# A two-layer decoder trunk on one core: mixer placed on more ticks, order of key scores, gathers and last sums changed

**Trace summary.** How to read it: one execution, slowest core, us unless ns; L and a number is a source line. 1 busy time by engine, 2 the same in 40 slices (tenths; PEclk the granted TensorE clock), 3 DMA queues, 4 the chain that set the end, 5 groups by cost and what they waited for, 6 DMA issues and landing times.

```text
span 1945.9 us, 19701 instructions
## 1 busy us (share of the span) xinstructions
PE 1599.4 (82%) x5142; PEld 785.3 (40%) x5142; DVE 1354.0 (70%) x3704; ACT 381.1 (20%) x1192; POOL 1140.7 (59%) x1085
## 2 busy tenths in 40 slices
PE   7998688899896768898887669899978777777776
PEld 3553634454353423444435343345434443222222
DVE  1431477878777776787866777787877687777753
ACT  2321121322120121132212112132212112111111
POOL 2000266565657777555666776656656777777773
PEclk9999889899998989999998889999998998999999
DMA  9667599999999999999999999999999999999996
GB/s 352 226 197 252 219 413 411 407 404 370 413 411 388 410 400 399 410 408 411 381 412 390 407 411 411 387 403 412 400 411 410 389 375 412 409 409 409 409 409 260
DMA packets 211848, 740.25 MB, mean 380 GB/s; under 512 B 21800, under 2 KB 34692, under 8 KB 211736
## 3 DMA queue, kind: packets, MB, share of 16 engines
q0 software_dynamic: 147984, 537.42, 69.8%
q1 hardware_dynamic: 63752, 201.56, 27.0%
HBM read 737.85 MB, written 1.05 MB: 380 GB/s over the span
## 4 chain that ended last, share of the span: by engine, by line
PE 37%; DMA 27%; DVE 18%; issue 10%; POOL 6%; ACT 2%; POOLq 0%; DVEq 0%; SPq 0%; ACTq 0%
DMA rows<-in_peer_u_dram,gidx 24%; PE acc L844 13%; PE pmm L562 12%; POOL rows L1160 6%; DVE rows L1550 6%; PE pmm L822 5%; DVE x L1576 3%; PE pmm L598 1%; PE psc L622 1%; DMA rows<-in_peer_v_dram,gidx 1%; PE paux L550 1%; PE ppo L646 1%; PE ppo L637 1%; DMA wring<-in_peer_w_q_dram 1%; DMA wring<-in_w_in_dram 1%
## 5 line engine op out<-in xcount | busy, mean ns | idle before, releaser
L844 PE MATMUL acc<-rows,diag 128*128 128x512 f32 x1568 | 797.2, 643 | 235.1 <-ACT diag L1115 145.7
L1160 POOL DMA_INDIRECT rows<-in_peer_u_dram,gidx x512 | 555.9, 1086 | 380.6 <-DVE x L1576 184.6
L1160 POOL DMA_INDIRECT rows<-in_peer_v_dram,gidx x512 | 558.9, 1092 | 208.0 <-issue 145.5
L1550 DVE CUSTOM_DVE_ANT_0 rows<-rows,hn 128x1024 f32<-128x1024 f32 x388 | 474.6, 1224 | 179.4 <-DMA rows<-in_peer_u_dram,gidx 172.6
L844 PEld LDWEIGHTS acc<-rows,diag 128*128 128x128 f32 x1568 | 297.1, 203 | 640.8 <-issue 418.9
L562 PE MATMUL pmm<-wring,hT 128*128 128x512 f32 x1024 | 506.1, 615 | 13.2 <-DMA wring<-in_w_in_dram 9.8
L562 PEld LDWEIGHTS pmm<-wring,hT 128*128 128x128 f32 x1024 | 191.6, 199 | 208.0 <-issue 188.9
L1115 ACT ACTIVATE diag<-ident,wv 128x128 f32<-128x128 f32 x392 | 145.8, 392 | 343.6 <-DVE wv L1569 340.7
L1550 DVE CUSTOM_DVE_ANT_0 rows<-rows,pmm 128x1024 f32<-128x1024 f32 x124 | 151.4, 1221 | 84.0 <-DMA rows<-in_peer_u_dram,gidx 82.2
L1576 DVE SCALAR_TENSOR_TENSOR x<-rows,wv,x 128x1024 f32<-128x1024 f32 x120 | 154.3, 1286 | 0.1
L822 PEld LDWEIGHTS pmm<-hT,wring 128*128 128x128 f32 x1024 | 126.1, 199 | 31.3 <-issue 16.9
(11 more groups left out here) (249 smaller groups left out, 1215.9 us busy)
## 6 DMA issues: line engine op xcount, KB each, us to landing
wring<-in_w_in_dram SPq DMA_DIRECT2D x96, 1024.0 KB, 9.5
wring<-in_peer_w_q_dram SPq DMA_DIRECT2D x32, 1024.0 KB, 10.0
wring<-in_w_in_dram SPq DMA_DIRECT2D x16, 1040.0 KB, 9.3
wring<-in_w_out_dram SPq DMA_DIRECT2D x16, 1024.0 KB, 9.1
wring<-in_nsa_w_v_dram SPq DMA_DIRECT2D x8, 1024.0 KB, 30.8
rows<-in_peer_u_dram,gidx POOLq DMA_INDIRECT x512, 10.6
rows<-in_peer_v_dram,gidx POOLq DMA_INDIRECT x512, 10.7
w1k<-in_nsa_w_k_dram SPq DMA_DIRECT2D x2, 2048.0 KB, 22.2
```

The costliest lines, as they stand in the source:

```text
L844: last = mmul(acc[:, half, :], diag[:, m % NDIAG, :], rows[:, n % ROWS, 512 * half:512 * half + 512], start=first, stop=True, skip_group_c ...
L1160: nc.gpsimd.indirect_dma_start(out=rows[:, n % ROWS, :], out_offset=None, in_=table.rearrange("l e d -> (l e) d"), in_offset=bass.Indirect ...
L1550: V.tensor_tensor_reduce(out=rows[:, r, :], in0=rows[:, r, :], in1=h, scale=1.0, scalar=0.0, op0=ALU.mult, op1=ALU.add, accum_out=actv[:, ...
```

**Starting point.**

| | us |
|---|---|
| time before, median of 3 runs | 1949.18 (1947.83 to 1950.43) |
| the profiled execution: its time / its span | 1947.65 / 1945.9 |
| TensorE matmuls busy | 1599.4 (82%) |
| VectorE busy | 1354.0 (70%) |
| GpSimd busy | 1140.7 (59%) |
| ScalarE busy | 381.1 (20%) |
| data moved | 740.25 MB, mean 380 GB/s |
| share of the chain of waits: TensorE / DMA / VectorE | 37% / 27% / 18% |

**Computes.**

```python
for l in range(DEPTH):                                   # DEPTH = 2, x is 256 x 1024 float32
    h = rms_norm(x, norm1_g[l])
    proj = h @ w_in[l]
    ...                                                  # four branches: o_fox, o_lru, o_dil, o_nsa
    gates = jax.nn.sigmoid(mg).reshape(B, S, N_BRANCHES, D)
    merged = (gates[:, :, 0] * (o_fox @ w_br_fox[l]) + gates[:, :, 1] * (o_lru @ w_br_lru[l])
              + gates[:, :, 2] * (o_dil @ w_br_dil[l]) + gates[:, :, 3] * (o_nsa @ w_br_nsa[l]))
    x = x + merged @ w_out[l]
    h2 = rms_norm(x, norm2_g[l])
    x = x + peer_ffn(h2, peer_w_q[l], peer_sub_keys[l], peer_u[l], peer_v[l])

def peer_ffn(x, w_q, sub_keys, u, v):                    # blocks of 128 tokens, 8 heads, 16 experts a head
    def block(xb):
        q = (xb @ w_q).reshape(PEER_BLOCK, PEER_HEADS, 2, PEER_D_KEY // 2)
        s = jnp.einsum('thpd,pnd->thpn', q, sub_keys).astype(jnp.float32)
        v_half, i_half = lax.top_k(s, k)
        cand = v_half[:, :, 0, :, None] + v_half[:, :, 1, None, :]
        ...
        top_s, pos = lax.top_k(cand.reshape(PEER_BLOCK, PEER_HEADS, k * k), k)
        expert = jnp.take_along_axis(cand_idx.reshape(...), pos, axis=-1)
        g = jax.nn.softmax(top_s, axis=-1)
        act = jax.nn.gelu(jnp.einsum('td,thkd->thk', xb, u[expert]))
        return jnp.einsum('thk,thkd->td', (g * act), v[expert])
```

**Patch.**

- Gate chunks are placed 2 on 3 ticks instead of 3 on 4, so that the mixer's output chunk begins at tick 185 of its 256 instead of 177; the queries of head 0 follow at 201 to 204 (before 193 to 196), those of heads 1 to 7 are placed 9 on 4 ticks at 205 to 254 (before: heads 1 to 3 at 197 to 208 and heads 4 to 7 at 242 to 257, 4 on a tick).
- The key scores of head g + 2 move from tick 16 to tick 24 of the block of head g, the search of the top experts on VectorE, laid one tick behind, moves with them, and the exponential of the softmax moves from tick 5 to 14. Head 1 of the first step has its key scores right behind its queries.
- GpSimd waits for the dots of row m and gathers V for it, and only then gathers U for row m + 5.
- Of the last 12 rows, VectorE sums four (501, 504, 507, 510) instead of TensorE.

```diff
--- before.py
+++ after.py
@@ -102,12 +102,14 @@
 
 
 TICKS = 256
-KEYS_AT = 16
+KEYS_AT = 24
 HP_FROM = TOPK * PH * (STEPS - 1) + 4
 
 
 def by_vector(n):
-    return n // (TOPK * PH) < STEPS - 1 and n % TOPK in DVE_ROWS
+    if n // (TOPK * PH) < STEPS - 1:
+        return n % TOPK in DVE_ROWS
+    return n >= TOPK * UNITS - 12 and n % 3 == 0
 
 
 SUMS_DVE = [sum(by_vector(m) for m in range(n + 1)) for n in range(TOPK * UNITS)]
@@ -138,7 +140,7 @@
     gate, br = [], []
     t = e + 1
     for i in range(4):
-        gate.append(spread(16, t, 3, 4))
+        gate.append(spread(16, t, 2, 3))
         if i == 0:
             out["cmp"] = max(e + 18, gate[0][-1] + 1)
         ready = (out["cmp"] + 8, out["cmp"] + 28, e + 12 + HP * (SLC0 - 1) + 14, e + 12 + HP * (HEADS - 1) + 12)[i]
@@ -150,7 +152,8 @@
     out["mT"] = t + 1
     out["out"] = spread(16, t + 5, 2, 1)
     out["x"] = out["out"][-1] + 1
-    q = spread(64, out["x"] + 8, 4, 1) + spread(64, 242, 4, 1)
+    q = spread(16, out["x"] + 8, 4, 1)
+    q += spread(112, q[-1] + 1, 9, 4)
     out["q"] = [q[16 * h:16 * h + 16] for h in range(PH)]
     return out
 
@@ -163,9 +166,10 @@
 C1 = C0 + 7
 T_NORM2 = TK["x"] + 2
 FIRST = TK["q"][0][15] + 1 - TICKS
+SECOND = TK["q"][1][15] + 1 - TICKS
 EARLY = 10
 assert TK["out"][-1] < T_NORM2 and T_NORM2 + 5 < TK["q"][0][0] and TK["q"][0][15] < TICKS - 64 + KEYS_AT
-assert TK["q"][3][15] < 242 and TK["q"][7][15] < TICKS + TK["gain1"] - EARLY
+assert TK["q"][7][15] < TICKS + TK["hT0"] - 1 - EARLY
 assert H0 + HP * (HEADS - 1) + 10 <= TK["mT"]
 
 
@@ -853,7 +857,9 @@
                         weigh(n)
                     if tick == FIRST:
                         key_scores(0)
-                    if -1 <= g < UNITS - 2 and j == KEYS_AT:
+                    if tick == SECOND:
+                        key_scores(1)
+                    if 0 <= g < UNITS - 2 and j == KEYS_AT:
                         key_scores(g + 2)
                     for lane in lanes:
                         lane.to(tick)
@@ -1128,7 +1134,7 @@
                     n = (tick + 1 - SUM_AT) // 2
                     if tick % 2 == 1 and 0 <= n < TOPK * UNITS and not by_vector(n):
                         diagonal(n)
-                    if -1 <= g < UNITS - 1 and j == 5:
+                    if -1 <= g < UNITS - 1 and j == 14:
                         softmax_exp(g + 1)
                     for lane in lanes:
                         lane.to(tick)
@@ -1164,6 +1170,9 @@
 
                 for m in range(-LEAD, TOPK * UNITS):
                     n = m + LEAD
+                    if m >= 0:
+                        pool.wait_ge(dots_done, m + 1)
+                        gather(peer_v, m)
                     if n < TOPK * UNITS:
                         if n % TOPK == 0:
                             g = n // TOPK
@@ -1176,9 +1185,6 @@
                         if n >= ROWS:
                             sums_wait(pool, n - ROWS)
                         gather(peer_u, n)
-                    if m >= 0:
-                        pool.wait_ge(dots_done, m + 1)
-                        gather(peer_v, m)
 
             @block.vector
             def _(dve):
```

**Forecast.** The prediction took the gathers, on DMA engines at 411 GB/s, to bound the kernel. It summed 8.5 us from the dips, 3.5 at the end and 0 at the start to 12 us less: 1937 us, range 1922 to 1951.

**Effect.** Slower: a run takes 1.3% more time than it did.

| | before | after |
|---|---|---|
| median of the runs, us | 1949.81 (1947.83 to 1951.24, 4 runs) | 1975.44 (1971.17 to 1979.53, 4 runs) |
| ratio after / before, 95% interval | | 1.0132, 1.0102 to 1.0162 |
| profiled execution: time / span, us | 1947.65 / 1945.9 | 1979.09 / 1977.3 |

The account below looks back on a forecast made before the run.

Parts of the forecast that it names:

- What bounds the kernel: From 500 to 550 us the gathers keep the DMA engines busy without a break at 411 GB/s; bytes stay the same.
- The step that failed: Three stretches below 411 GB/s, at the mixer's dense part and the query burst: 8.5 us of 14 come back.
- the start: Order kept up to head 0's key scores, then still a wait for the query weights' second half: 0, give or take 3.
- V ahead of U: GpSimd's gathers: earlier V lets its sum free the slot sooner; waits 180.8 and 197.1 us, mostly hidden behind saturated DMA.
- the strongest way to a slower time: U for row m + 5 needs row m's dots, experts come later, queues run dry, dips double: 1960 us; slower 0.11.
- The end: TensorE's six last sums take 10.55 us; rows 507 and 510 move to VectorE: 3.5 us less.

**Why the prediction was wrong.**

**What bounds the kernel: right.** The gathers do. With the DMA engines busy the kernel moves 409 to 413 GB/s before and after, and the last step, which has only gathers and sums, took about the same time: its rows 400 to 496 took 250.3 us before and 249.1 after. The bytes did not change (740.2 MB), so the loss is time in which the engines moved less: a mean of 374 GB/s instead of 380.

**The step that failed: that the change thins the dips at the mixer's dense part and at the queries, and gives 8.5 us of 14 back.** Neither dip got thinner. The slower gates were to thin the dip of the dense part; alone they left it as it was, 370 GB/s from 450 to 500 us where it had been 372, and the kernel took 5.5 us longer. In the whole change it came 50 us earlier (407 to 375 GB/s from 400 to 450, 372 to 402 from 450 to 500), which was the later keys' doing: with them taken back it stood in its old place (400 and 371). At the queries, the prediction read their burst as the reason for the dip and the spreading as its cure. It did not ask what the gap between the queries of heads 0 to 3 and those of heads 4 to 7 was for. Four of the five weight slots hold the first half of the query weights until head 3 is done; only then are the last loads of the second half sent. Before, 33 ticks lay between, and TensorE did sums in them. With the heads in an unbroken row, TensorE's program stands at head 4 until the loads have landed: 20.2, 18.4 and 18.6 us in steps 2 to 4, 57 us in the chain of waits, with the sum of one row made in all of it, so that TensorE freed next to no slot. Behind the last of them GpSimd waited 10.4 us for a sum ahead of its next gather, and the DMA engines fell to a share of 0.79 and 281 GB/s. The sign was in the profile before: in the first step the same wait stood in the chain with 14.9 us. The prediction named it for the start and priced it at zero there, rightly, and did not see that the new order makes it in every step.

**The main cause of the loss.** The unbroken row of queries, which stops TensorE's sums until the weights have landed; it is enough for the loss, but other parts of the change would have cost most of it without it. 28.0 of the 31 us by which the profiled execution is longer lie in the three junctions of steps, 32 to 40 rows each, where the queries stand; some 21 of them are a lower rate (385, 386 and 361 GB/s for 406, 409 and 390), some 7 bytes of the weight streams that before moved beside other rows. The unbroken queries, put alone into the kernel before, made it slower by 1.22% (1974.6 us), as much as the whole change (1.32%), and lost 20.9 us in those junctions, with waits of GpSimd for TensorE's sums of up to 11.2 us (3.6 before). That they are enough is shown. That they are the only cause is not so: with the old queries in the changed kernel it still took 1970.8 us, and with a gap that removes the weight waits 1967.3, both against 1975.4 and with intervals that overlap its own. Only in the changed kernel were the stops taken away while the queries stayed spread; that it is the stops and not the spreading that cost 25.5 us in the kernel before rests on those waits, not on a run of its own. The other parts cost too: later keys alone 0.65% (7.9 us of it in the junctions), slower gates alone 0.29% (10.6 us of its profile lie there). Put alone, the parts add up to some 45 us, and the whole costs 25.6, so they cover each other: the later keys cost 11 us alone, and taking them back from the whole returned 2.5, within the noise; with the faster gates back, the whole took 1981.7 us, so the 5.5 us did not come back. The last sums were not tried alone. That rows which are late for one reason are not made late again by the next would explain it, but is argued only.

**V ahead of U: the waits went as told, the time did not.** The forecast was that an earlier V frees slots sooner. The wait for VectorE's sums ahead of gathers fell from 180.8 to 20.9 us, that of TensorE's weight loads for V rows from 197.1 to 15.0. But these waits were worth no time: with V first alone they fell to 27.9 and 13.6 us, and the kernel took 4 us longer. The second was also read too large: 197.1 us is what the weight loads waited, which run beside the matmuls; the matmuls themselves waited 77.1 us for V rows (300 to 1900 us). And the price was the one named in the prediction as the strongest way to a slower time: U for a row five ahead then waits for one more row's dots. GpSimd's waits for dots rose from 36.1 to 191.7 us (300 to 1900 us), and the median time from a gather's issue to its landing fell from 10.6 to 9.2 us for U and from 10.7 to 9.1 for V; with U first again it was 10.6 and 10.9. At nearly the same rate that is about a seventh fewer gathers under way, by estimate. Alone V first made the kernel 0.24% slower; in the whole change, with U first again, 10.6 us came back, the largest return of any part. In the profile that gain lay in the mixer's stretches between the junctions. That the shorter queue gives out under the mixer's unevenness fits this, but is argued only.

**The other way in the prediction, 1960 us,** let the dips double because V first and the later experts empty the gathers' queues. It had the right mechanism for a part (the two parts alone cost 4 and 11 us), but left out the stops of TensorE; any slower time was given a chance of 0.11.

**The end: right in kind, half in size.** 3.5 us were forecast for two rows less on TensorE; from the last dots to the end it took 20.0 us instead of 21.7, so 1.7. The term that was mis-sized is the matmul: 0.44 us each before, 0.55 after. TensorE had idled 4.4 us ahead of them, and its granted clock was 0.83 over the stretch, so part of it ran at the lower of its two levels (1.2 and 2.4 GHz); before, it had idled 1.7 us and the clock was 1.00. The Trainium skill, page "TensorE: Matmul & The Clock Gate", section "Part 1: The HAM clock gate (the "warmup" mystery)", tells of the same two levels, an idle engine falling to the lower. The trace agrees, with 0.83 here.

**The start: right.** Zero, give or take 3, was forecast; the first dots began at 218.4 us instead of 219.3. With the new queries but without the early key scores of head 1, the first dots began at 245.2.

**What to carry to other kernels.**

Before a gap in a hand-made order is closed, ask which load lands in it: find the slot that the next operand needs, what frees it, and the time from issue to landing under full DMA load, and keep that much other work between. A wait that disappears is a gain only if what it held up was late: here waits of 378 us fell to 36 and the kernel was slower. Under saturated DMA engines count instead what keeps the queue full, and weigh a row of lookahead before giving it away. A dip that leaves its place in a table of fixed stretches may only have moved: look at the stretches beside it. Where parts of a change are measured, measure them both alone and taken back: here one part cost 11 us alone and 2.5 in the whole, and another 4 alone and 10.6 in the whole.

**What the runs showed of the hardware.**

- Loads of 1 MB issued while the gathers saturate the engines landed about 5 us apart (1575.97, 1580.93, 1585.92 us by the matmuls that waited for them), although at 402 GB/s 1 MB alone would be 2.6 us: they got about half the rate, by this estimate.
- A stop of TensorE of 18 to 20 us did not empty the DMA engines while it lasted (shares of 1.01, 1.00 and 0.98 over the three). Behind the last one, where GpSimd waited 10.4 us for a slot that a sum frees, the share fell to 0.79 over ten microseconds; over ten microseconds behind the first two it was 1.07 and 1.01. The stops themselves:

```profile
618.00:640.00 22.00, 6.06 (x19) 3.69 (x18) 11.00 (x35) 1.45 (x5) 12.85 (x13) 0.68 1.01 390
1103.00:1122.00 19.00, 2.93 (x10) 2.34 (x11) 8.83 (x25) 0.90 (x3) 11.99 (x12) 0.61 1.00 395
1567.00:1586.00 19.00, 2.52 (x9) 1.94 (x9) 9.90 (x25) 0.90 (x3) 10.95 (x11) 0.61 0.98 380
```

These are stretches of the kernel after, as above; the granted clock (0.68, 0.61, 0.61) fell with the idle engine, and the first matmuls behind a stop are slower too: the four of a sum took 3.62 us at 1586.93, against 1.88 at 1564.27, ahead of the stop.
